# Five norms after a residual update: where the second spread, the eight scalings and the additions stand

## The chip, the cores and the metric

The kernel runs on one core of a Trainium2 chip, all in float32. The metric is the device time of one execution in microseconds. Engines are named as in the profile: PE (TensorE), PEld (its weight loads), DVE (VectorE), ACT (ScalarE), POOL (GpSimd), SP (SyncE, which here only issues DMAs; its queue is SPq).

## The reference, cut to what matters

Two transformer blocks run one after the other over 512 tokens of width 1024. Each sublayer ends in a normalized residual update, and the next sublayer begins with a norm of the updated residual:

```python
h = h + rmsnorm(mixed @ w_out[layer], ln_mix_post[layer])      # update
f = rmsnorm(h, ln_ffn_pre[layer])                              # norm behind it
f = (silu(f @ w_ffn_gate[layer]) * (f @ w_ffn_up[layer])) @ w_ffn_down[layer]
h = h + rmsnorm(f, ln_ffn_post[layer])                         # update; layer loop: norm behind it
...
x = x + gt1 * rmsnorm_2(y, p['g_post_mix'])                    # second block, gains and shifts
h = modulate(rmsnorm_2(x, p['g_pre_ffn']), sh2, sc2)           # from a modulation c @ w_mod
```

This pair (update, then norm) occurs five times; after the last update the result is only written out. The modulation rows `silu(c) @ w_mod` of the second block depend on no activation, so the kernel computes them in pieces ("fills") at places where PE would otherwise wait.

## The kernel before, in words

Activations lie feature-major: 1024 features are 8 chunks of 128 partitions x 512 tokens. `k.H` holds the residual, `j.src` the sublayer's output, A (and B) the normed input of the next sublayer. Each engine runs its own instruction list, written out in order by phase functions; semaphores join them. Nothing reorders at run time.

The five joint norms are the phases ffn_norm0 (at 216 us of the trace), layer_norm0 (618), ffn_norm1 (940), layer_norm1 (1342) and ffn_norm2 (2100). Each goes like this:

1. PE sums squares into column sums (L321). ACT takes the root (L398), DVE inverts it (L403), and PE spreads the inverse over 128 partitions into PSUM bank 1 (`spread_tensor`, L328: the first spread, four matrix products, eight records of 128x128 in the trace).
2. The sum of squares of the *updated* residual is put together from three sums (`joint_total_vector`, L551 to L555), so the second root (L560), its inverse (L403 again) and the second spread (L328 again, into bank 6) need not wait for the update itself.
3. The update, chunk by chunk: DVE scales the sublayer's output (`scale_update_vector`, L423), then chunk c is added to the residual: for chunks 0, 2, 3, 5, 6 on POOL (L443) through three temporaries in SBUF, for chunks 1, 4, 7 on DVE (L430) through a temporary in PSUM bank 7.
4. Each updated chunk is scaled by the second inverse (`scale_chunk_vector`, L498: the outputs). In layer_norm1 and ffn_norm2 ACT then adds a shift (L595). layer_norm0 makes two outputs, B and then A.

`JOINT_ORDER` is the list, written by hand, in which DVE mixes the scalings, its own additions and the outputs. `norm_phase` sets PE's order: first spread, second spread, then the parts of the fill.

The fill is, in four of the five phases, a piece of the modulation: `products` (L2704: 32 matrix products with a 2-column weight, 64 records of 256 columns, one piece of 1 MB weights in each of all four slots of the weight ring, each waited for before the first product), then ACT copies the rows (L2724) and PE turns them (L2712). In layer_norm0 it is the keys and values of the second memory projection (`keys`, `values`; L619 and L650).

SP loads weights into the ring of four slots (L115). A load into a slot waits until PE has counted the slot's earlier tile as used (`half_done`). So behind the four modulation tiles the next sublayer's first weights are requested only when `products` is done.

Behind the phase PE goes straight on (`Lead`, `phase.soft`) with the next sublayer: ffn_up (L2069, then L2128 for ffn_norm0 and ffn_norm1; L1783 for ffn_norm2) or an input projection (L641, L619). Its first products wait for the weights and for each output chunk (`normed`); its third product waits in `settle` until DVE, ACT and POOL have finished the phase. `wait_all_scaled` holds a product until bank 1 has been read by the last scaling.

Of the kernel before, what the change touches and what calls it, by code (L numbers as in the profile page):

```python
# [16 lines left out]
ALU = mybir.AluOpType  # L17
# [319 lines left out]
def load_power_table(k, act):  # L337
# [3 lines left out]

POOL_CHUNKS = (0, 2, 3, 5, 6)
# [3 lines left out]
JOINT_ORDER = (("scale", 0), ("invert", 0), ("scale", 1), ("scale", 2), ("add", 1), ("scale", 3), ("out", 0), ("out", 1),  # L346
               ("scale", 4), ("out", 2), ("scale", 5), ("add", 4), ("out", 3), ("scale", 6), ("scale", 7), ("out", 4),
               ("add", 7), ("out", 5), ("out", 6), ("out", 7))
# [3 lines left out]
class PostNorm:  # L352


    def __init__(self, k, src, gain, scratch, last=KD - 1):
        self.src, self.gain, self.last = src, gain, last
        self.acc, self.sq = view(k.M, scratch, S), view(k.M, scratch + S, 2, S)
        self.root = view(k.M, scratch + 3 * S, P)
        self.tmp = view(k.M, A_TMP, 3, S)
        self.sums, self.rstd = k.bank[SUM_BANK][:, 0:P], k.bank[POST_BANK]  # L360
        self.nth, k.posts = k.posts, k.posts + 1
        self.joint = None
        s = k.post_sems
        self.squared, self.added, self.summed, self.rooted, self.inverted, self.spread, self.scaled, self.moved, self.renewed = (
            s[x] for x in POST_SIGNALS)
# [45 lines left out]
def scale_update_vector(k, dve, j, c):  # L411

    if c in POOL_CHUNKS:
        n = POOL_CHUNKS.index(c)
        if n >= 3:
            dve.wait_ge(j.moved, len(POOL_CHUNKS) * j.nth + n - 2)
        out, done = j.tmp[:, n % 3, :], j.scaled
    else:
        n = VECTOR_CHUNKS.index(c)
        if n >= 1:  # L420
            dve.wait_ge(j.renewed, 2 * (len(VECTOR_CHUNKS) * j.nth + n))
        out, done = k.bank[TMP_BANK], j.renewed
    dve.scalar_tensor_tensor(out=out, in0=j.src[:, c, :], scalar=j.gain(c), in1=j.rstd, op0=ALU.mult, op1=ALU.mult).then_inc(done, 1)  # L423


def add_update_vector(k, dve, j, c):

    n = 2 * (len(VECTOR_CHUNKS) * j.nth + VECTOR_CHUNKS.index(c))
    dve.wait_ge(j.renewed, n + 1)
    dve.tensor_tensor(k.H[:, c, :], k.H[:, c, :], k.bank[TMP_BANK], ALU.add).then_inc(j.renewed, 1)  # L430
# [9 lines left out]
def update_pool(k, pool, j):  # L440
    for n, c in enumerate(POOL_CHUNKS):
        pool.wait_ge(j.scaled, len(POOL_CHUNKS) * j.nth + n + 1)
        pool.tensor_tensor(k.H[:, c, :], k.H[:, c, :], j.tmp[:, n % 3, :], ALU.add).then_inc(j.moved, 1)  # L443


def wait_all_scaled(eng, j):
    eng.wait_ge(j.renewed, 2 * (len(VECTOR_CHUNKS) * j.nth + len(VECTOR_CHUNKS) - 1) + 1)


def wait_updated(eng, j, c):  # L450
    if c in POOL_CHUNKS:
# [111 lines left out]
def joint_vector(k, dve, j):  # L563

    post = j.post
    invert_vector(k, dve, post)
    joint_total_vector(k, dve, j)
    dve.wait_ge(post.spread, post.nth + 1)
    waited = False
    for what, c in JOINT_ORDER:  # L570
        if what == "scale":
            scale_update_vector(k, dve, post, c)
        elif what == "add":
            add_update_vector(k, dve, post, c)
        elif what == "invert":
            invert_vector(k, dve, j)
        else:
            if not waited:
                dve.wait_ge(j.spread, j.nth + 1)
                waited = True  # L580
            wait_updated(dve, post, c)
            scale_chunk_vector(k, dve, j, c, j.outs[0])
    for out in j.outs[1:]:
        for c in range(KD):
            scale_chunk_vector(k, dve, j, c, out)


def shift_scalar(k, act, j, chunks=range(KD)):

    for gain, dst, shift in j.outs:  # L590
        if shift is None:
            continue
        for c in chunks:
# [60 lines left out]
def build(nc, a, out, stop=None, consts=None):  # L654
    k = Kit()
    k.a = a
    with ExitStack() as ctx:
# [23 lines left out]
        k.norms, k.sums, k.posts, k.outs = 0, 0, 0, 0  # L681
# [118 lines left out]
def norm_phase(k, name, pre, post, fills=None):  # L800
# [5 lines left out]
    def tensor(k, pe):  # L806
        spread_tensor(k, pe, post)
        spread_tensor(k, pe, pre)
        for part in parts:
            part(k, pe)  # L810

    def scalar(k, act):
# [36 lines left out]
def mem_projection(k, L):  # L849
# [1821 lines left out]
class Adaptive:  # L2671
# [1327 lines left out]
def second_block_phases(k, stop, out):  # L3999
# [22 lines left out]
    post = PostNorm(k, Y, lambda c: derived_col(k, "pf", c), A_SCR)  # L4022
# [122 lines left out]
```

## Time and profile before

| what | value |
|---|---|
| median of 3 runs | 2535.95 us (2533.66 to 2541.5) |
| profiled execution, its own time | 2539.48 us |
| its span | 2537.7 us |
| PE busy | 2412.0 us, 95% |
| DVE busy | 1644.3 us, 65% |
| ACT / POOL busy | 577.5 us, 23% / 180.3 us, 7% |
| mean granted clock of PE | 0.985 |

Times inside the trace are counted from the start of the span. The granted clock is the share of full speed that PE was given: 1 is 2.4 GHz and 0.5 is 1.2 GHz. The share of an engine's busy time says little here: the phases concerned are some 15 us each, in which PE stands still several times; what matters is what PE waits for there, and whether the stage behind is paced by PE.

### The profile page before, as it was taken

How to read it: one execution, taken by the hardware profiler on the slowest of the kernel's cores; microseconds unless marked ns; L12 is line 12 of the kernel's file. 1: busy time of each engine (PE TensorE's matmuls, PEld its weight loads, DVE VectorE, ACT ScalarE, POOL GpSimd, SP SyncE). 2: the span in 40 equal slices, each digit the busy share in tenths (PEclk: the TensorE clock that was granted, in tenths of full speed). 3: DMA queues.
4: the chain of work that ended last, by engine and by line, in shares of the span. 5: the costliest groups of instructions: out<-in, count | busy, mean ns of one | idle time of the engine just before them, and what ended most of it. 6: DMA issues, size and time to landing. Idle time of an engine off the chain costs nothing.

```text
span 2537.7 us, 48962 instructions
## 1 busy us (share of the span) xinstructions
PE 2412.0 (95%) x21192; PEld 1930.0 (76%) x21192; DVE 1644.3 (65%) x2861; ACT 577.5 (23%) x1086; POOL 180.3 (7%) x146
## 2 busy tenths in 40 slices
PE   8998999999999999999998989998888898999998
PEld 5945999988786448999884755457888746888887
DVE  5539999955444459999645564566656447777733
ACT  2122222110003421222101043224443322212101
POOL 0001111000000001110000000003322100000000
PEclk9999999999999999999999989999999999999999
DMA  5325767333221027765324202200000023223222
GB/s 173 125 83 149 167 166 173 80 85 112 84 84 35 1 67 184 173 154 129 96 82 152 68 17 64 59 1 3 4 4 4 26 95 116 91 76 100 63 77 76
DMA packets 253869, 221.97 MB, mean 87 GB/s; under 512 B 9671, under 2 KB 251752, under 8 KB 253656
## 3 DMA queue, kind: packets, MB, share of 16 engines
q1 hardware_dynamic: 232242, 197.78, 25.3%
q0 software_dynamic: 21120, 20.97, 5.7%
q8 instruction: 168, 2.75, 0.5%
q14 instruction: 45, 0.37, 0.0%
q10 hardware_dynamic: 294, 0.09, 0.0%
HBM read 216.71 MB, written 2.10 MB: 86 GB/s over the span
## 4 chain that ended last, share of the span: by engine, by line
PE 73%; DVE 19%; issue 4%; DMA 1%; SPq 1%; ACT 1%; POOL 0%; DVEq 0%; POOLq 0%; ACTq 0%
PE psum L2439 15%; PE psum L1783 11%; PE psum L619 7%; PE psum L3349 6%; PE psum L1450 5%; PE psum L1446 4%; PE psum L1228 4%; PE psum L2128 2%; PE psum L3904 2%; PE psum L2069 2%; DVE sbuf L2254 2%; DVE sbuf L2257 1%; DVE sbuf L2271 1%; DVE sbuf L2255 1%; DVE sbuf L2269 1%
## 5 line engine op out<-in xcount | busy, mean ns | idle before, releaser
L2128 PE MATMUL psum<-sbuf 128*128 128x128 f32 x3920 | 446.3, 276 | 4.0 <-DVE sbuf L2251 3.7
L2128 PEld LDWEIGHTS psum<-sbuf 128*128 128x128 f32 x3920 | 441.0, 192 | 9.3 <-issue 6.9
L2439 PE MATMUL psum<-sbuf 128*128 128x256 f32 x1716 | 371.0, 379 | 0.4 <-DVE sbuf L2467 0.4
L2439 PEld LDWEIGHTS psum<-sbuf 128*128 128x128 f32 x1716 | 325.9, 190 | 45.1 <-issue 0.7
L1783 PE MATMUL psum<-sbuf 128*128 128x256 f32 x1232 | 267.7, 381 | 3.7 <-DMA sbuf<-in_w_up_dram 3.7
L1783 PEld LDWEIGHTS psum<-sbuf 128*128 128x128 f32 x1232 | 235.1, 191 | 35.9 <-DMA sbuf<-in_w_up_dram 3.7
L3349 PE MATMUL psum<-sbuf 64*64 64x64 f32 (+1 forms) x5952 | 211.2, 224 | 33.5 <-DVE sbuf L3741 10.2
L3349 PEld LDWEIGHTS psum<-sbuf 64*64 64x64 f32 x5952 | 196.3, 136 | 45.3 <-issue 25.6
L619 PE MATMUL psum<-sbuf 128*128 128x512 f32 (+3 forms) x560 | 205.5, 524 | 0.3 <-issue 0.3
L619 PEld LDWEIGHTS psum<-sbuf 128*128 128x128 f32 (+2 forms) x560 | 104.5, 188 | 93.0 <-issue 87.0
L2491 DVE TENSOR_TENSOR sbuf<-sbuf,psum 128x256 f32<-128x256 f32 x84 | 33.8, 420 | 166.7 <-PE psum L2439 164.9
L443 POOL TENSOR_TENSOR sbuf<-sbuf 128x512 f32<-128x512 f32 x30 | 38.0, 1273 | 1399.3 <-DVE sbuf L423 1399.2
L2150 ACT ACTIVATE sbuf<-psum 128x896 f32<-128x896 f32 x80 | 73.1, 914 | 278.3 <-PE psum L2128 278.3
L1450 PE MATMUL psum<-sbuf 128*128 128x256 f32 (+2 forms) x536 | 122.3, 389 | 0.0
L1450 PEld LDWEIGHTS psum<-sbuf 128*128 128x128 f32 x536 | 99.1, 190 | 23.5 <-issue 3.2
L1228 PE MATMUL psum<-sbuf 128*128 128x512 f32 x256 | 115.7, 601 | 0.6 <-DVEq L728 0.6
L1446 PEld LDWEIGHTS psum<-sbuf 128*128 128x128 f32 x1008 | 113.8, 192 | 2.8 <-issue 2.4
L1446 PE MATMUL psum<-sbuf 128*128 128x128 f32 x1008 | 113.8, 275 | 0.0
L3806 POOL TENSOR_TENSOR sbuf<-sbuf 128x512 f32<-128x512 f32 x60 | 75.0, 1273 | 543.7 <-DVE sbuf L3730 513.3
L1867 DVE TENSOR_TENSOR sbuf<-sbuf,psum 128x256 f32<-128x256 f32 x154 | 59.6, 417 | 72.9 <-PE psum L1783 72.9
L1508 DVE TENSOR_TENSOR sbuf<-sbuf,psum 128x256 f32<-128x256 f32 (+1 forms) x119 | 53.4, 451 | 71.0 <-PE psum L1450 39.7
L1279 DVE TENSOR_REDUCE sbuf<-psum 128x1 f32<-128x256 f32 (+3 forms) x80 | 36.8, 460 | 83.3 <-PE psum L1164 47.2
(335 smaller groups left out, 3328.3 us busy)
## 6 DMA issues: line engine op xcount, KB each, us to landing
sbuf<-in_w_mod_dram SPq DMA_DIRECT2D x24, 1024.0 KB, 5.2
sbuf<-in_w_ffn_gate_dram SPq DMA_DIRECT2D x22, 1024.0 KB, 6.7
sbuf<-in_w_ffn_up_dram SPq DMA_DIRECT2D x22, 1024.0 KB, 7.1
sbuf<-in_w_ffn_down_dram SPq DMA_DIRECT2D x32, 704.0 KB, 6.0
sbuf<-in_w_up_dram SPq DMA_DIRECT2D x22, 1024.0 KB, 7.3
sbuf<-in_w_out_dram SPq DMA_DIRECT2D x12, 1024.0 KB, 6.8
sbuf<-in_w_in_dram SPq DMA_DIRECT2D x12, 1024.0 KB, 5.7
sbuf<-in_w_down_dram SPq DMA_DIRECT2D x16, 704.0 KB, 6.0
```

What stands on the lines that cost most here:

```text
L619: mm = pe.matmul(bank, w[:, q, c0:c0 + m], rhs(k0 + q), start=start and q == 0, stop=stop and q == kc - 1)
L1228: mm = pe.matmul(bank_of(b), tiles[b // 2][:, q, (b % 2) * P:(b % 2) * P + P], MIX[:, q, :], start=q == 0, stop=q == KD - 1)
L1446: mm = pe.matmul(self.bank(p)[:, t * P:(t + 1) * P], x[:, q, :], w[:, q, :], start=q == 0, stop=q == 3)
L1450: mm = pe.matmul(self.bank(p)[:, c0:c1], w[:, q, :], x[:, q, :], start=q == 0, stop=q == 3)
L1508: dve.tensor_tensor(out, base, flat(self.bank(p)), ALU.add).then_inc(self.added, 1)
L1783: mm = pe.matmul(bank, w[:, q, :], rhs[:, q, :], start=q == 0, stop=q == 3)
L1867: dve.tensor_tensor(out, base, bank_of(u, p, t), ALU.add).then_inc(s["added"], 1)
L2128: mm = pe.matmul(k.psum[:, at:at + P], weights(g, m, p, q), moving(m, p, q), start=q == 0 and p in (1, 2) and m in (1, 2, 5, 3), stop=q == ...
L2150: act.activation(hold(g, to), pair(pair_of(g, m)), ACT.Copy).then_inc(s["copied"], 1)
L2439: mm = pe.matmul(bank_of(g, p), wt[:, q, :], rhs_of[p][:, q, :], start=q == 0, stop=q == UNITS - 1)
L3349: mm = pe.matmul(out[h], lhsT[h], rhs[h], start=start, stop=stop)
L3806: pool.tensor_tensor(split(LOFF[lv]), split(GB[g % 2][:, :, 0, :]), both_level(lv), ALU.mult).then_inc(sems["loff"], 1)
```

## The change

- The norm phases put the first part of the fill between the two spreads (`norm_phase`); for that the memory projection's keys are split in two parts, the first of them in bank 3, since bank 2 is still being read.
- DVE does the eight update scalings in a row (with the second inversion after the first of them), into five temporaries in SBUF instead of three, and then the outputs. `JOINT_ORDER` is gone.
- In the five joint norms all eight additions are done by POOL. The final update (`final=True`) keeps five on POOL and three on DVE.
- ACT does the modulation's row copy before all eight shifts instead of between the fourth and the fifth.
- `wait_all_scaled` now counts the scalings themselves.

```diff
-JOINT_ORDER = (("scale", 0), ("invert", 0), ("scale", 1), ("scale", 2), ("add", 1), ("scale", 3), ("out", 0), ("out", 1),
...
+TMPS = 5
...
-    def __init__(self, k, src, gain, scratch, last=KD - 1):
+    def __init__(self, k, src, gain, scratch, last=KD - 1, final=False):
...
-        self.tmp = view(k.M, A_TMP, 3, S)
+        self.pooled = POOL_CHUNKS if final else tuple(range(KD))
+        self.moved_before, k.moved_chunks = k.moved_chunks, k.moved_chunks + len(self.pooled)
+        self.tmp = view(k.M, A_TMP, TMPS, S)
...
 def scale_update_vector(k, dve, j, c):
-    if c in POOL_CHUNKS:
-        n = POOL_CHUNKS.index(c)
-        if n >= 3:
-            dve.wait_ge(j.moved, len(POOL_CHUNKS) * j.nth + n - 2)
-        out, done = j.tmp[:, n % 3, :], j.scaled
+    if c in j.pooled:
+        n = j.pooled.index(c)
+        if n >= TMPS:
+            dve.wait_ge(j.moved, j.moved_before + n - TMPS + 1)
+        out, done = j.tmp[:, n % TMPS, :], j.scaled
...
 def update_pool(k, pool, j):
-    for n, c in enumerate(POOL_CHUNKS):
-        pool.wait_ge(j.scaled, len(POOL_CHUNKS) * j.nth + n + 1)
-        pool.tensor_tensor(k.H[:, c, :], k.H[:, c, :], j.tmp[:, n % 3, :], ALU.add).then_inc(j.moved, 1)
+    for n, c in enumerate(j.pooled):
+        pool.wait_ge(j.scaled, j.moved_before + n + 1)
+        pool.tensor_tensor(k.H[:, c, :], k.H[:, c, :], j.tmp[:, n % TMPS, :], ALU.add).then_inc(j.moved, 1)
...
 def wait_all_scaled(eng, j):
-    eng.wait_ge(j.renewed, 2 * (len(VECTOR_CHUNKS) * j.nth + len(VECTOR_CHUNKS) - 1) + 1)
+    eng.wait_ge(j.scaled, j.moved_before + KD)
...
 def joint_vector(k, dve, j):
     dve.wait_ge(post.spread, post.nth + 1)
-    waited = False
-    for what, c in JOINT_ORDER:
...
-            wait_updated(dve, post, c)
-            scale_chunk_vector(k, dve, j, c, j.outs[0])
-    for out in j.outs[1:]:
-        for c in range(KD):
+    scale_update_vector(k, dve, post, 0)
+    invert_vector(k, dve, j)
+    for c in range(1, KD):
+        scale_update_vector(k, dve, post, c)
+    dve.wait_ge(j.spread, j.nth + 1)
+    for out in j.outs:
+        for c in range(KD):
+            wait_updated(dve, post, c)
             scale_chunk_vector(k, dve, j, c, out)
...
 def norm_phase(k, name, pre, post, fills=None):
     def tensor(k, pe):
         spread_tensor(k, pe, post)
+        for part in parts[:1]:
+            part(k, pe)
         spread_tensor(k, pe, pre)
-        for part in parts:
+        for part in parts[1:]:
             part(k, pe)
     def scalar(k, act):
...
-        shift_scalar(k, act, pre, range(0, 4))
         if fills and fills.scalar:
             fills.scalar(k, act)
-        shift_scalar(k, act, pre, range(4, KD))
+        shift_scalar(k, act, pre)
...
 def mem_projection(k, L):
     def keys(k, pe):
-        wk = k.pe_stream.take(KD, 256)
-        for b in range(2):
-            block_feature(pe, k.bank[2 + b][:, :NM], wk, b * P, P, lambda q: MN[:, q, :], KD).then_inc(k.half_done, 1)
+        k.mem_keys = k.pe_stream.take(KD, 256)
+        block_feature(pe, k.bank[3][:, :NM], k.mem_keys, 0, P, lambda q: MN[:, q, :], KD).then_inc(k.half_done, 1)
+
+    def more_keys(k, pe):
+        block_feature(pe, k.bank[2][:, :NM], k.mem_keys, P, P, lambda q: MN[:, q, :], KD).then_inc(k.half_done, 1)
...
-        self.rows = view(k.M, A_TMP + 3 * S, 256)
+        self.rows = view(k.M, A_TMP + TMPS * S, 256)
...
-    post = PostNorm(k, Y, lambda c: derived_col(k, "pf", c), A_SCR)
+    post = PostNorm(k, Y, lambda c: derived_col(k, "pf", c), A_SCR, final=True)
```

PE's list in ffn_norm0, before (L321 sums squares, L328 the two spreads, L2704 and L2712 the fill, L2069 the next sublayer's first unit):

```order
L321 MATMUL psum<-sbuf 32x128 x28
L328 MATMUL psum<-sbuf 128x128 x8
L2704 MATMUL psum<-sbuf 2x256 x32
L2712 MATMUL psum<-sbuf 128x2 x8
L2069 MATMUL psum<-sbuf 128x256 x56
```

and of the same place now (the file's lines have moved: L2699 and L2707 are the fill, L2064 the first unit):

```order
L321 MATMUL psum<-sbuf 32x128 x28
L328 MATMUL psum<-sbuf 128x128 x4
L2699 MATMUL psum<-sbuf 2x256 x32
L328 MATMUL psum<-sbuf 128x128 x4
L2707 MATMUL psum<-sbuf 128x2 x8
L2064 MATMUL psum<-sbuf 128x256 x56
```

The 32 products have moved in front of the second spread; ffn_norm1, layer_norm1 and ffn_norm2 change in the same way.

PE's list in layer_norm0, before (L619 keys, L650 values, L641 the next projection's first block):

```order
L328 MATMUL psum<-sbuf 128x128 x8
L619 MATMUL psum<-sbuf 128x256 x16
L650 MATMUL psum<-sbuf 128x256 x16
L641 MATMUL psum<-sbuf 128x512 x8
```

and now (L611 keys, L642 values, L633 the first block):

```order
L328 MATMUL psum<-sbuf 128x128 x4
L611 MATMUL psum<-sbuf 128x256 x8
L328 MATMUL psum<-sbuf 128x128 x4
L611 MATMUL psum<-sbuf 128x256 x8
L642 MATMUL psum<-sbuf 128x256 x16
L633 MATMUL psum<-sbuf 128x512 x8
```

Half of the keys have moved in front of the second spread.

DVE's list in ffn_norm0, before (L423 scalings, L403 the second inversion, L430 additions, L498 outputs):

```order
L423 SCALAR_TENSOR_TENSOR sbuf<-sbuf,psum 128x512
L403 RECIPROCAL sbuf<-sbuf 128x128
L423 SCALAR_TENSOR_TENSOR psum<-sbuf,psum 128x512
L423 SCALAR_TENSOR_TENSOR sbuf<-sbuf,psum 128x512
L430 TENSOR_TENSOR sbuf<-sbuf,psum 128x512
L423 SCALAR_TENSOR_TENSOR sbuf<-sbuf,psum 128x512
L498 SCALAR_TENSOR_TENSOR sbuf<-sbuf,psum 128x512 x2
L423 SCALAR_TENSOR_TENSOR psum<-sbuf,psum 128x512
L498 SCALAR_TENSOR_TENSOR sbuf<-sbuf,psum 128x512
```

and now, to the end of the norm:

```order
L423 SCALAR_TENSOR_TENSOR sbuf<-sbuf,psum 128x512
L403 RECIPROCAL sbuf<-sbuf 128x128
L423 SCALAR_TENSOR_TENSOR sbuf<-sbuf,psum 128x512 x7
L498 SCALAR_TENSOR_TENSOR sbuf<-sbuf,psum 128x512 x8
```

The three additions have left DVE, and no output stands ahead of a scaling any more.

## Rows read from the trace of the kernel before

**Rows 1.** Page, part 4: the chain that ended last, by engine.

```profile
PE 73%; DVE 19%; issue 4%; DMA 1%; SPq 1%; ACT 1%; POOL 0%; DVEq 0%; POOLq 0%; ACTq 0%
```

**Rows 2.** Waits, 205 to 246 us: total us, times, longest us.

```profile
PE psum L2069 <- DMA sbuf<-in_w_ffn_gate_dram: 4.6, 1, 4.6
PE psum L328 <- DVE sbuf L403: 2.1, 1, 2.1
```

**Rows 3.** Chain in order of time, 200 to 480 us: start us, us, what.

```profile
222.24 5.26 PE psum L2704 x64
227.50 5.44 DMA sbuf<-in_w_ffn_gate_dram
232.99 25.96 PE psum L2069 x112
```

**Rows 4.** Stretches: busy us (count) of PE, PEld, DVE, ACT, POOL; clock, DMA.

```profile
222.40:225.80 3.40, 3.40 (x39) 1.34 (x35) 3.40 (x6) 0.00 (x0) 2.48 (x2) 0.50 0.02 5
625.20:628.60 3.40, 3.40 (x11) 2.66 (x10) 3.40 (x7) 0.00 (x0) 2.53 (x2) 0.50 0.00 0
1359.70:1365.80 6.10, 6.10 (x8) 2.48 (x9) 5.46 (x5) 0.44 (x1) 0.00 (x0) 0.50 1.10 350
1566.30:1570.00 3.70, 3.67 (x72) 1.96 (x76) 0.55 (x2) 0.63 (x1) 0.00 (x0) 1.00 0.00 0
```

**Rows 5.** Timeline, ffn_norm0: start us, us, engine, line, operation; idle before.

```profile
214.53 0.37 SPq L115 DMA_DIRECT2D sbuf<-in_w_mod_dram  x1
217.85 1.16 PE L328 MATMUL psum<-sbuf 128*128 128x128 f32 x8
219.42 0.74 DVE L423 SCALAR_TENSOR_TENSOR sbuf<-sbuf,psum 128x512 f32<-128x512 f32 x1
220.08 0.95 DVE L403 RECIPROCAL sbuf<-sbuf 128x128 f32<-128x128 f32 x1
220.34 1.27 POOL L443 TENSOR_TENSOR sbuf<-sbuf 128x512 f32<-128x512 f32 x1 [219.89 <-DVE sbuf L423]
230.56 2.06 DVE L498 SCALAR_TENSOR_TENSOR sbuf<-sbuf,psum 128x512 f32<-128x512 f32 x3
233.39 1.23 DVE L2308 TENSOR_TENSOR sbuf<-sbuf 128x1024 f32<-128x1024 f32 x1 [0.22 <-issue]
```

**Rows 6.** DMA issues, 205 to 245 us: KB each, median us to landing.

```profile
sbuf<-in_w_mod_dram SPq DMA_DIRECT2D x1, 1024.0 KB, 5.2
```

**Rows 7.** Timeline, 1560 to 1572 us: the fill's products in another phase.

```profile
1566.33 3.63 PE L2704 MATMUL psum<-sbuf 128*2 128x256 f32 x64 [0.37 <-issue]
```

**Rows 8.** Line L443, whole trace: duration ns min/median/max.

```profile
L443 POOL TENSOR_TENSOR sbuf<-sbuf x30: 1258/1274/1286, 220.3 to 2529.4; 128x512 f32<-128x512 f32 x30
```

**Rows 9.** Waits of DVE, 233 to 262 us, then 956.8 to 985.

```profile
DVE sbuf L2203 <- PE psum L2069: 3.2, 4, 1.3
...
DVE sbuf L2203 <- PE psum L2069: 3.0, 4, 1.3
```

**Rows 10.** Timeline, layer_norm0.

```profile
620.95 1.16 PE L328 MATMUL psum<-sbuf 128*128 128x128 f32 x8
625.18 8.76 PE L619 MATMUL psum<-sbuf 128*128 128x256 f32 x32
633.66 7.32 DVE L498 SCALAR_TENSOR_TENSOR sbuf<-sbuf,psum 128x512 f32<-128x512 f32 x11
633.77 7.07 PE L650 MATMUL psum<-sbuf 128*128 128x256 f32 x32
```

**Rows 11.** Timeline of SP's queue, 1310 to 1346 us.

```profile
1327.66 9.87 SPq L115 DMA_DIRECT2D sbuf<-in_w_mod_dram  x4
```

**Rows 12.** Timeline, the fill's products in ffn_norm1, layer_norm1, ffn_norm2.

```profile
946.12 5.25 PE L2704 MATMUL psum<-sbuf 128*2 128x256 f32 x64
...
1349.03 5.18 PE L2704 MATMUL psum<-sbuf 128*2 128x256 f32 x64
...
2106.25 5.32 PE L2704 MATMUL psum<-sbuf 128*2 128x256 f32 x64
```

More of the change, by code:

```diff
@@ L345 @@
                 ("scale", 6), ("scale", 7), ("add", 7))
-JOINT_ORDER = (("scale", 0), ("invert", 0), ("scale", 1), ("scale", 2), ("add", 1), ("scale", 3), ("out", 0), ("out", 1),
-               ("scale", 4), ("out", 2), ("scale", 5), ("add", 4), ("out", 3), ("scale", 6), ("scale", 7), ("out", 4),
-               ("add", 7), ("out", 5), ("out", 6), ("out", 7))
 TMP_BANK, POST_BANK, JOINT_BANK, PRE_BANK, SUM_BANK = 7, 1, 2, 6, 7
 class PostNorm:
-    def __init__(self, k, src, gain, scratch, last=KD - 1):
+    def __init__(self, k, src, gain, scratch, last=KD - 1, final=False):
         self.src, self.gain, self.last = src, gain, last
@@ L420, in scale_update_vector @@
         if n >= 1:
-            dve.wait_ge(j.renewed, 2 * (len(VECTOR_CHUNKS) * j.nth + n))
+            dve.wait_ge(j.renewed, 2 * n)
         out, done = k.bank[TMP_BANK], j.renewed
@@ L426, in add_update_vector @@
 def add_update_vector(k, dve, j, c):
-    n = 2 * (len(VECTOR_CHUNKS) * j.nth + VECTOR_CHUNKS.index(c))
+    n = 2 * VECTOR_CHUNKS.index(c)
     dve.wait_ge(j.renewed, n + 1)
@@ L568, in joint_vector, with shift_scalar @@
     dve.wait_ge(post.spread, post.nth + 1)
-    waited = False
-    for what, c in JOINT_ORDER:
[L571 to L580, printed above, removed]
+    scale_update_vector(k, dve, post, 0)
[5 more added lines that the diff above has]
+        for c in range(KD):
             wait_updated(dve, post, c)
-            scale_chunk_vector(k, dve, j, c, j.outs[0])
-    for out in j.outs[1:]:
-        for c in range(KD):
             scale_chunk_vector(k, dve, j, c, out)
-def shift_scalar(k, act, j, chunks=range(KD)):
+def shift_scalar(k, act, j):
     for gain, dst, shift in j.outs:
@@ L592, in shift_scalar @@
             continue
-        for c in chunks:
+        for c in range(KD):
             act.wait_ge(j.scaled, j.shifted + c + 1)
@@ L680, in build @@
         k.dve_steps, k.act_steps = sem("dve_steps"), sem("act_steps")
-        k.norms, k.sums, k.posts, k.outs = 0, 0, 0, 0
+        k.norms, k.sums, k.posts, k.outs, k.moved_chunks = 0, 0, 0, 0, 0
         k.norm_sems = {s: sem(f"norm_{s}") for s in NORM_SIGNALS}
@@ L873, in vector @@
             dst = KM[:, b, :] if b < 2 else VM[:, b - 2, :]
-            dve.tensor_copy(dst, k.bank[2 + b][:, :NM])
-    return Phase(f"mem_projection{L}", sync=sync, tensor=[keys, values, None], vector=vector)
+            dve.tensor_copy(dst, k.bank[(3, 2, 4, 5)[b]][:, :NM])
+    return Phase(f"mem_projection{L}", sync=sync, tensor=[keys, more_keys, values], vector=vector)
 def beside(phase, other, at_step):
```

6 lines of the change are left out of this document (3 added, 3 removed).

## The prediction, made before the change was run

> **What bounds the kernel now.** I read the chain of waits of the whole page first. Nearly three quarters of it is PE, and POOL has no share [rows 1]. So a change to the norms pays where PE stands still in them, and only if the stage behind is paced by PE. Next come the waits around ffn_norm0 (one of five such phases; the pattern repeats in all). PE waits twice: 2.1 us for the second inverse between the two spreads, and 4.6 us for the next sublayer's first weights [rows 2]. The chain in order of time says how these hang together: the fill's 64 product records (5.26 us) start behind the second spread, their end releases the load of in_w_ffn_gate (5.44 us), and its landing starts the next 26 us of PE [rows 3]. So the start of `products` sets the start of the next sublayer, one load later. DVE's outputs are not what is late there: the last three begin at 230.56 and end at 232.62 [rows 5], PE starts at 232.99 [rows 3].
>
> The stretches with the granted clock add the third piece. After the 2.1 us in which PE stands still the clock falls to 0.50 (1.2 GHz) from 222.4 to 225.8, while the products run [rows 4]. In another phase the same 64 records, entered from a busy PE, take 3.63 us [rows 7] at clock 1.00 [rows 4]. Half speed costs 1.7 us of the 5.3.
>
> **ffn_norm0, step by step.** The first spread ends at 217.85 + 1.16 = 219.0 [rows 5]. Now the products stand behind it, but they want all four weight pieces, and the last is requested at 214.53 [rows 5] and takes 5.2 us [rows 6]: 219.7. PE then waits 0.7 instead of 2.1 us, so I take the full clock: 219.75 + 3.63 = 223.4, before 222.24 + 5.26 = 227.5. The load, and with it the first block of ffn_up, comes 4.1 us earlier, about 228.9.
>
> Is anything else late then? DVE scales from 219.42. Its scalings follow each other by 0.66 us (three operations of this size in 2.06 with 0.74 for the last [rows 5]), and the inversion adds 0.87. Eight end at 219.42 + 8 x 0.66 + 0.87 = 225.6. The second spread is issued behind the products: 223.4 + 1.2 = 224.6, in time. The first four outputs, which the first block needs, are done by 225.6 + 4 x 0.66 = 228.3, before the weights.
>
> POOL now adds eight chunks at 1.27 us [rows 8]. The first starts at 220.34; the second waits for its scaling, which comes behind the inversion, until about 221.9; the last ends at 221.9 + 7 x 1.27 = 230.8. With five temporaries scaling 5 needs addition 0 (221.6), well before. So the last output starts at 230.8, where before it started at 230.56 + 2 x 0.66 = 231.9: DVE is done 1.1 us earlier and waits for POOL some 0.6 us. The small modulation operations behind it take as long as before, so the phase closes at about 232.3 (before, L2308 behind it began at 233.39 [rows 5]). PE reaches `settle` at its third product, behind 16 records of 0.215 us at full clock (32 in 7.07, the last 0.2 of which nothing follows [rows 10]): 228.9 + 3.4 = 232.3 at the earliest, so nothing is held.
>
> DVE then counts as well, since the sums and combinations of ffn_up keep it busy for most of the stage. Its 1.1 us would cap the gain, but it waits 3.2 us for PE inside the first unit [rows 9], which disappears as PE comes earlier: 1.1 + 3.2 = 4.3, above PE's 4.1. So 4.1 us.
>
> **ffn_norm1 and ffn_norm2.** The products end at 946.12 + 5.25 = 951.37 and 2106.25 + 5.32 = 2111.57 [rows 12]; by the same steps 4.0 us earlier each. In ffn_norm1 DVE's cap is 1.1 + 3.0 [rows 9] = 4.1. In ffn_norm2 the outputs pass through ACT; ACT has copied the modulation rows before the first output is there, so moving that copy in front of the shifts costs nothing; should the products be late, all eight shifts wait behind it. Together 8.0 us.
>
> **layer_norm1.** Its four pieces are requested by 1327.66 + 9.87 = 1337.5 [rows 11], long before. The products start after first spread: 1349.03 [rows 12] less the second spread (1.2) and the wait (2.1) is 1345.75; plus 3.63 is 1349.4, before 1354.2. 4.8 us; if the weights held it as in the others, 4.0.
>
> **layer_norm0.** The fill is keys and values. Its weights are there, since PE goes straight into them at 625.18 [rows 10]. They start right behind the first spread, 620.95 + 1.16 = 622.1 [rows 10], instead of behind the second. Half of the keys, 16 records of 0.215, take 3.45 us and fill the 2.1 us; the second spread still stands in front of the rest. The wait is saved (2.1), and the half-clock stretch of 3.4 us that follows it [rows 4] costs 1.7 less. PE ends 640.84 - 3.7 = 637.1. Output B must be complete by then: the last addition moves with the phase to 633.9, the last B output ends at 634.6. 3.7 us. (Before, B's last output was the third of the eleven that begin at 633.66 [rows 10].)
>
> **Additions on POOL at nothing?** The three additions and the PSUM scalings leave DVE; POOL's five more additions lie beside DVE's scalings and outputs, and only the 0.6 us above is uncovered. POOL's next work, the weight transfers of ffn_up, is queued behind them, but the phase's end holds it anyway. Not shown by this trace are eight additions without a gap; the bounds are the fastest and slowest of 30, 1258 and 1286 ns [rows 8], many of them beside a busy DVE, and twice that if the engines shut each other out. I take 1.27.
>
> The Trainium skill (SBUF — State Buffer, "SBUF: two separate sides") speaks against such additions: GpSimd and VectorE share a pair of ports as an exclusive lock, which a VectorE operation with two SBUF inputs takes while GpSimd reads SBUF, and the other blocks for the whole instruction. L423 and L498 read one input from SBUF and one from PSUM [rows 5], so by this rule nothing blocks either; with the inverse in SBUF it would be the case of twice the time.
>
> **Sum.** 4.1 + 3.7 + 4.0 + 4.8 + 4.0 = 20.6 us. One deduction: PE stands still before each next sublayer as now, and restarts at half clock. In layer_norm1 that stretch already lasts over 6.1 us [rows 4], twice the 3.4 of the others. Where it falls depends on the new starts; a long one more costs 1.7. I deduct one: 18.9. Against the profiled execution's own 2539.5 that is 2520.6; it lies 3.5 above the median of 2535.95, from which I forecast 2517.
>
> The final phase keeps its order; its two waits for free temporaries are gone, but they held nothing. The first memory projection only swaps banks. Both zero.
>
> **Rivals.**
> - *The clock stays low.* The products still fall into half clock in all five phases: PE does have waits around the column sums too. For it: five falls out of five now. Against it: these waits are there now, and the clock stood at full until the 2.1 us came on top. Price 5 x 1.7 = 8.5: 2517 + 8.5 = 2525.5.
> - *DVE paces ffn_up after all.* If the 3 us waits inside the first unit do not shrink with PE, the two ffn_up stages gain only DVE's 1.1: 2 x 3.0 less, 2523. For it: behind the first unit DVE works almost without a gap. Against: these waits name PE as what ended them.
> - *The early load is hidden anyway or the time is given back later.* The next sublayer starts early, and a transfer or a wait behind it takes the microseconds back in most phases: 2533. Against: the next sublayer's loads are all released by PE's progress and shift with it.
> - *Slower: GpSimd's additions become the bound.* If an addition takes 2.54 us beside VectorE, the last one ends at 220.3 + 8 x 2.54 = 240.7, the phase closes at 242.2, and `settle` holds PE, which before reached its third product at 232.99 + 3.4 + 1.7 = 238.1 (eight records at half clock, eight at full): +4.1. The same in ffn_norm1 and ffn_norm2; layer_norm0's last B output comes at 644.5 against a start at 640.9: +3.6; layer_norm1's shifts end about when PE wants the last chunk: 0. In all +16: 2552. It decides from about 2.0 us per addition. Against: 1286 ns is the slowest of thirty.
>
> **How the numbers follow.** Forecast 0.62, low clock 0.14, DVE pacing 0.10, given back 0.09, slower 0.05. The likeliest alone spans 2511 to 2521: 20.6, plus 1.7 if layer_norm1's long stretch becomes short, from a start 2.3 below the median (2533.66), down to two more long stretches above. The range takes in the low clock and DVE pacing with a further 4 us for both falling together: 2510 to 2530. About 0.3%, 7.6 us, is what a measurement of this kernel can tell from no change. The first three cases are faster (0.86, less 0.02 for the ones that fall short): 0.84; within 0.3% the fourth and those 0.02: 0.11; slower 0.05.
>
> **What would show it.** Right: the wait before the second spread gone and the products at about 3.6 us with clock 1.00; the load of ffn_gate released near 223.4 and PE starting ffn_up near 229; L443 still at 1.27 us, eight in a row; DVE's waits for L2069 gone. Wrong: products of 5.3 us at 0.50; L443 above 1.3 us, or DVE's outputs waiting for POOL by more than 1 us each phase; PE held at its third product; ffn_up's start early but its end not.

## The result and the profile after

The changed kernel takes 2516.3 us (median of 4 runs, 2513.96 to 2525.05) beside 2536.6 us of the kernel before on the same chip: a ratio of 0.9928, 95% interval 0.9913 to 0.9942. Run again beside later experiments (6 runs) it took 2518.8, ratio 0.9929 (0.9916 to 0.9942). Against 2537 that is 18.0 us less. 2517 was forecast.

The profiled execution has a span of 2512.2 us against 2537.7. In the chain of the whole page the shares hardly move (compare [rows 1]): the change shortens stretches, it does not change what bounds the kernel.

```profile
PE 74%; DVE 18%; issue 4%; DMA 1%; ACT 1%; POOL 0%; SPq 0%; DVEq 0%; POOLq 0%; ACTq 0%
```

PE's waits from 205 to 246 us, to be read beside [rows 2] (L2064 is the old L2069, L2699 the old L2704): the 2.1 us for the second inverse are gone, the products wait 0.7 for their last weight piece instead, and the wait for the next weights is 0.6 shorter.

```profile
PE psum L2064 <- DMA sbuf<-in_w_ffn_gate_dram: 4.0, 1, 4.0
PE psum L2699 <- DMA sbuf<-in_w_mod_dram: 0.7, 1, 0.7
```

The timeline of ffn_norm0 (start, us, engine, line, operation; in brackets the idle time before it) answers [rows 5]. The whole phase began 0.32 us earlier than before (first root, L398, at 216.12 instead of 216.44), so times are best read from there.

```profile
217.53 1.16 PE L328 MATMUL psum<-sbuf 128*128 128x128 f32 x8
219.37 3.63 PE L2699 MATMUL psum<-sbuf 128*2 128x256 f32 x64 [0.68 <-DMA sbuf<-in_w_mod_dram]
220.02 9.98 POOL L443 TENSOR_TENSOR sbuf<-sbuf 128x512 f32<-128x512 f32 x8 [219.57 <-DVE sbuf L423]
220.63 4.60 DVE L423 SCALAR_TENSOR_TENSOR sbuf<-sbuf,psum 128x512 f32<-128x512 f32 x7
222.93 1.16 PE L328 MATMUL psum<-sbuf 128*128 128x128 f32 x8
223.01 0.37 SPq L115 DMA_DIRECT2D sbuf<-in_w_ffn_gate_dram  x1
225.14 4.69 DVE L498 SCALAR_TENSOR_TENSOR sbuf<-sbuf,psum 128x512 f32<-128x512 f32 x7
228.27 2.85 PE L2064 MATMUL psum<-sbuf 128*128 128x256 f32 x8 [3.96 <-DMA sbuf<-in_w_ffn_gate_dram]
230.03 0.75 DVE L498 SCALAR_TENSOR_TENSOR sbuf<-sbuf,psum 128x512 f32<-128x512 f32 x1 [0.20 <-POOL sbuf L443]
231.56 1.23 DVE L2303 TENSOR_TENSOR sbuf<-sbuf 128x1024 f32<-128x1024 f32 x1 [0.22 <-issue]
```

The products stand between the two spreads and take 3.63 us instead of the 5.26 of [rows 3]. The load is requested at 223.01, and PE starts ffn_up at 228.27, 4.4 us ahead of its old place when both are counted from the root (12.15 us behind it instead of 16.55). GpSimd's eight additions follow each other by 1.25 us, VectorE waits 0.20 us for the last, and its first operation of ffn_up comes 15.4 us behind the root instead of 16.95.

Stretches with the granted clock (columns as in [rows 4]): 1.00 (2.4 GHz) over the products and over the keys of layer_norm0, where before 3.4 us of each ran at 0.50; the half speed after the wait for the weights is still there.

```profile
219.40:222.90 3.50, 3.50 (x64) 1.56 (x64) 3.50 (x6) 0.23 (x1) 2.83 (x3) 1.00 0.02 5
229.40:232.60 3.20, 3.05 (x8) 1.97 (x7) 2.75 (x9) 0.38 (x1) 0.60 (x1) 0.50 1.10 349
618.00:625.00 7.00, 7.00 (x38) 6.28 (x37) 6.97 (x13) 0.40 (x1) 5.77 (x5) 1.00 0.00 0
```

VectorE's waits for PE in the first units of ffn_up, 225 to 300 us and then 940 to 1010 us, once each, shrank but did not vanish (they were 3.2 and 3.0 in [rows 9]):

```profile
DVE sbuf L2198 <- PE psum L2064: 1.0, 1, 1.0
...
DVE sbuf L2198 <- PE psum L2064: 1.2, 1, 1.2
```

layer_norm0 (against [rows 10]): half of the keys, second spread, the rest, all at full speed, and PE goes on into the next projection 17.5 us behind its root instead of 21.6.

```profile
617.67 3.62 PE L611 MATMUL psum<-sbuf 128*128 128x256 f32 x16
621.12 1.05 PE L328 MATMUL psum<-sbuf 128*128 128x128 f32 x8
622.01 3.62 PE L611 MATMUL psum<-sbuf 128*128 128x256 f32 x16
625.47 7.07 PE L642 MATMUL psum<-sbuf 128*128 128x256 f32 x32
632.80 1.53 PE L633 MATMUL psum<-sbuf 128*128 128x512 f32 x3 [0.26 <-DVE sbuf L498]
```

Cut at the roots of the five norms, with the last stage ending at the root of the final update, and compared stage by stage in us (one profile each; the second of the changed kernel from its later runs):

| from root of | before | after | after, again |
|---|---|---|---|
| ffn_norm0 | 403.1 | 399.1 | 399.5 |
| layer_norm0 | 320.8 | 315.1 | 315.1 |
| ffn_norm1 | 402.8 | 399.3 | 399.5 |
| layer_norm1 | 757.3 | 748.1 | 753.5 |
| ffn_norm2 | 420.2 | 417.5 | 416.0 |
| five stages | 2304.2 | 2279.1 | 2283.6 |

### The profile page after: what moved, and what is told of

Its sections match the earlier page's. It is cut to its first block, busy times and chain, and to the rows that moved or that the text cites. A ratio compares the mean times of both kernels' runs of the same rounds, so it can differ in the third digit from the quotient of the medians.

```text
span 2512.2 us, 48962 instructions
## 1 busy us (share of the span) xinstructions
PE 2401.6 (96%) x21192; PEld 1928.1 (77%) x21192; DVE 1635.1 (65%) x2846; ACT 577.2 (23%) x1086; POOL 197.2 (8%) x161
## 4 chain that ended last, share of the span: by engine, by line
PE 74%; DVE 18%; issue 4%; DMA 1%; ACT 1%; POOL 0%; SPq 0%; DVEq 0%; POOLq 0%; ACTq 0%
PE psum L2434 15%; PE psum L1778 11%; PE psum L611 8%; PE psum L3344 6%; PE psum L1445 5%; PE psum L1441 4%; PE psum L1223 4%; PE psum L2123 2%; PE psum L3899 2%; PE psum L2064 2%; DVE sbuf L2249 2%; DVE sbuf L2252 1%; DVE sbuf L2266 1%; DVE sbuf L2250 1%; DVE sbuf L2264 1%
## 5 line engine op out<-in xcount | busy, mean ns | idle before, releaser
L611 PE MATMUL psum<-sbuf 128*128 128x512 f32 (+3 forms) x560 | 204.0, 521 | 0.3 <-issue 0.3
L611 PEld LDWEIGHTS psum<-sbuf 128*128 128x128 f32 (+2 forms) x560 | 103.3, 186 | 92.4 <-issue 87.0
L443 POOL TENSOR_TENSOR sbuf<-sbuf 128x512 f32<-128x512 f32 x45 | 56.0, 1277 | 1373.1 <-DVE sbuf L423 1372.8
L3801 POOL TENSOR_TENSOR sbuf<-sbuf 128x512 f32<-128x512 f32 x60 | 74.9, 1270 | 535.9 <-DVE sbuf L3725 505.4
```

The source lines that it names most:

```text
L611: mm = pe.matmul(bank, w[:, q, c0:c0 + m], rhs(k0 + q), start=start and q == 0, stop=stop and q == kc - 1)
L3801: pool.tensor_tensor(split(LOFF[lv]), split(GB[g % 2][:, :, 0, :]), both_level(lv), ALU.mult).then_inc(sems["loff"], 1)
```

## Experiments

The theory: the early products open the gain, in full-clock time; in the two ffn stages VectorE sets the length, so its half of the change is needed as well. Rivals: one half does it alone; the clock does it; GpSimd's share costs or gains by itself. A stage below is named after the norm it begins with; the ffn stages are those of ffn_norm0 and ffn_norm1.

**The changed kernel again**, for the runs below.

> The changed kernel once more, unaltered, beside the next three on one chip. All theories expect a ratio of 0.993 to the kernel before, 2518 to 2521 us where that takes 2538.

Measured: 2518.8, ratio 0.9929, as told above. The fill's first part runs at full speed in all five phases of this profile too.

**TensorE's and ScalarE's order alone.**

```diff
         spread_tensor(k, pe, post)
+        for part in parts[:1]:
+            part(k, pe)
         spread_tensor(k, pe, pre)
-        for part in parts:
+        for part in parts[1:]:
             part(k, pe)
...  (keys in two parts, copy of the rows ahead of the shifts; VectorE and GpSimd as before)
```

> The kernel before with only TensorE's and ScalarE's order of the change: the fill's first part in front of the second spread, the keys split in two, the modulation rows copied ahead of the shifts. VectorE and GpSimd keep the old order and the old division of the additions (3 and 5). Theory: the order on TensorE opens the gain, but VectorE's order has to deliver. The products take 3.6 us and the first weights land some 4 us earlier, near 229, as in the changed kernel; but VectorE's first output now waits for a second spread that comes near 224 instead of 222, its last one ends at about 234 instead of 232.6, and TensorE's first block, which takes the outputs in their order, stops for the last ones. Each ffn stage then gains 1 to 3 us instead of 4, layer_norm0 some 3.5 (its fill covers the outputs), layer_norm1 1 to 3: about 2526 us against 2536.5 (2522 to 2530). Rival: the order on TensorE is everything, 2517 as with the whole change. Second rival: it brings nothing without the other half, 2535 or more.

Measured: 2522.6 us, ratio 0.9941 (0.9929 to 0.9953), 15 us less than before. Its ffn_norm0 (root at 218.04), from the timeline:

```profile
226.04 1.41 DVE L498 SCALAR_TENSOR_TENSOR sbuf<-sbuf,psum 128x512 f32<-128x512 f32 x2 [0.92 <-PE psum L328]
...
230.40 9.92 PE L2072 MATMUL psum<-sbuf 128*128 128x256 f32 x34 [4.17 <-DMA sbuf<-in_w_ffn_gate_dram]
...
236.00 1.23 DVE L2311 TENSOR_TENSOR sbuf<-sbuf 128x1024 f32<-128x1024 f32 x1 [0.22 <-issue]
```

PE starts ffn_up 12.4 us behind the root, as in the changed kernel. But VectorE, in its old order, meets the later second spread and waits 0.92 us, and its first operation of ffn_up comes 18.0 us behind the root, 2.5 later than after the whole change. The ffn stages take 401.0 us each: 2.1 and 1.9 us gained, where the whole change gains 4.0 and 3.5. layer_norm0 (316.8), layer_norm1 (749.4) and ffn_norm2 (416.9) lie near the changed kernel's. The theory held for the ffn stages and layer_norm0. It missed layer_norm1, which gained 8 us in this profile where 1 to 3 were expected, and with it the total: 15 us where about 10 were expected. And the first block did not stop for outputs, as I had thought; VectorE was late afterwards.

**VectorE's and GpSimd's half alone.** Scalings in a row, five buffers, all additions on GpSimd, with the old `tensor` of the norm phase (`for part in parts` behind both spreads) and the old place of the copy.

> The other half alone: eight scalings in a row into five buffers and all additions on GpSimd, while TensorE and ScalarE keep the order of the kernel before (both spreads, then the fill). Theory: the products still start behind the second spread, at half clock, and release the weights when they did before; VectorE ends 1 to 2 us earlier and nothing waits for that: 2535 us, 0 to 3 us under the kernel before. Rival: VectorE's 1.1 us per phase reach the end of the ffn stages, which VectorE paces: 5 to 6 us, 2531. Second rival: eight additions in a row on GpSimd cost time by themselves: 2538 or more.

Measured: 2537.1 us (11 runs), ratio 0.9998 (0.9990 to 1.0007): nothing. VectorE reaches ffn_up 1.5 us earlier, at 15.5 us behind the root, and waits longer for PE (225 to 300 us; 3.2 before, and in ffn_norm1's stage 5.1 for 3.0). The two stages take 402.4 and 404.2 us:

```profile
DVE sbuf L2207 <- PE psum L2073: 3.7, 4, 1.3
```

So the two halves do not simply add: 15 and 0.5 us apart, 18 together. The totals alone do not show that, since the intervals of TensorE's order alone and of the whole change overlap (0.9929 to 0.9953, 0.9913 to 0.9942). The ffn stages do: 401.0 and 401.0 us with the one half, 402.4 and 404.2 with the other, 399.1 to 399.5 with both, 403.1 and 402.8 with neither.

In this profile the products ran at 0.50 in only two of the four phases that have them, after the same wait of 2.1 us each time. The first lines are ffn_norm0 and ffn_norm1, the other two their clock:

```profile
224.23 3.63 PE L2708 MATMUL psum<-sbuf 128*2 128x256 f32 x64
...
946.31 4.62 PE L2708 MATMUL psum<-sbuf 128*2 128x256 f32 x64
```

```profile
224.30:227.80 3.50, 3.50 (x64) 1.50 (x64) 3.50 (x7) 0.00 (x0) 3.50 (x4) 1.00 0.02 5
945.00:948.40 3.40, 3.40 (x30) 1.79 (x33) 3.40 (x7) 0.00 (x0) 3.33 (x4) 0.50 0.02 5
```

The wait does not make the clock fall every time.

**The gap filled.** Two unread matmuls between the spreads of the kernel before.

```diff
         spread_tensor(k, pe, post)
+        for _ in range(2):
+            pe.matmul(k.bank[0][:, :], k.ident, k.M[:, O_CST:O_CST + 512], start=True, stop=True)
         spread_tensor(k, pe, pre)
```

> The kernel before with two matmuls of 128 x 512 that nobody reads put between the two spreads, where TensorE stands still for 2.1 us; nothing else is changed. Theory: the fall of the clock to 0.50 over the fill comes from this wait alone. With some 1.7 us of work in it the products run at 1.00 and take 3.6 instead of 5.3 us, the first weights land 1.7 us earlier, in five phases: 2528 us (2526 to 2532). Rival: the clock falls for another reason (the column sums with their waits ahead), the products stay at 5.3 us, and nothing changes: 2536.5. It separates the 1.7 us of the clock from the 2.1 us of the wait in each term of the sum.

Measured: 2532.9 us (12 runs), ratio 0.9983 (0.9975 to 0.9992): half of what was expected. Timeline and one stretch of ffn_norm0 (root at 217.64):

```profile
222.28 1.16 PE L328 MATMUL psum<-sbuf 128*128 128x128 f32 x8 [0.36 <-DVE sbuf L403]
223.37 3.64 PE L2706 MATMUL psum<-sbuf 128*2 128x256 f32 x64
...
232.42 5.76 PE L2071 MATMUL psum<-sbuf 128*128 128x256 f32 x14 [4.55 <-DMA sbuf<-in_w_ffn_gate_dram]
```

```profile
230.70:237.40 6.70, 4.98 (x12) 3.99 (x13) 6.45 (x14) 0.38 (x1) 0.57 (x1) 0.50 1.10 352
```

The products run at 1.00 in all four phases, and PE starts the next sublayer 14.8 us behind the root instead of 16.5. But the half-speed stretch that follows the landing is 6.8 us here where it was 3.4, in three of the four, and in the ffn stages VectorE still comes as late as before (16.9 us). The 1.7 us of the clock exist where the prediction looked; of five times that, about half is lost again behind it. The longer stretch and VectorE are what the profile shows there; how the loss divides between them is not shown.

**The wait for the weights filled.** The changed kernel with four unread matmuls of the same kind behind the fill, in the four phases with that wait.

```diff
         for part in parts[1:]:
             part(k, pe)
+        if name != "layer_norm0":
+            for _ in range(4):
+                pe.matmul(k.bank[0][:, :], k.ident, k.M[:, O_CST:O_CST + 512], start=True, stop=True)
```

> The changed kernel with four matmuls of 128 x 512 that nobody reads put behind the fill of ffn_norm0, ffn_norm1, layer_norm1 and ffn_norm2, where TensorE stands still for 3.9 to 4.2 us until the next sublayer's first weights land. Theory: the half clock of the stretches that follow (229.3, 942.6, 1342.0 and 2089.5 us in the changed kernel) comes from that wait; about 3.4 us of work in it keeps the clock at 1.00 and each next sublayer gains 1.7 us, ffn_norm2 up to 3.4: 2508 us against 2516 (2506 to 2512). Rival: these stretches are not on the path, since the first block then stops for VectorE's last outputs (the last one of ffn_norm0 ends at 230.8, the weights land at 228.3) and for the end of the phase: 2515 to 2517. Second rival: the added work runs past the landing or collides with the outputs: 2518 or more.

Measured: 2520.7 us (6 runs), ratio 0.9931 (0.9919 to 0.9943): no gain over the changed kernel. All four half-speed stretches are gone, but (ffn_norm0, root at 218.25):

```profile
230.63 1.99 PE L2067 MATMUL psum<-sbuf 128*128 128x256 f32 x8 [0.53 <-DMA sbuf<-in_w_ffn_gate_dram]
...
233.65 6.53 PE L2067 MATMUL psum<-sbuf 128*128 128x256 f32 x29 [1.03 <-DMA sbuf<-in_w_ffn_up_dram]
```

At full speed the first block takes 2.0 us instead of 2.85 and then waits 1.0 us for the second load. The rival held in the ffn stages (398.7 and 399.4 us). Behind ffn_norm2 the stage took 415.6 us, where two profiles of the changed kernel have 417.5 and 416.0, too little to be seen in the total. No version tried beats the changed kernel.

**VectorE delayed.** Five more operations, with results that nobody reads, of VectorE behind the outputs of the changed kernel.

```diff
+    for n in range(TMPS):
+        dve.scalar_tensor_tensor(out=post.tmp[:, n, :], in0=k.H[:, n, :], scalar=post.gain(n), in1=j.rstd, ...)
```

> The changed kernel with five more VectorE operations of 128 x 512 (3.3 us) behind the outputs of each joint norm, written to words that nobody reads. It asks which stages VectorE paces. Theory: ffn_norm0 and ffn_norm1 lead into stages that VectorE paces; there the 3.3 us come on top but for the 1.0 and 1.2 us that VectorE now waits for TensorE in the first units: 2 to 3 us each, 4 to 6 together, while layer_norm0, layer_norm1 and ffn_norm2, where TensorE paces what follows, pay 0 to 1 each: 2523 to 2527 us against 2519. Rival: TensorE paces everywhere, nothing changes: 2519. Second rival: VectorE paces all five, 15 us: 2534.

Measured: 2526.1 us, ratio 0.9953 (0.9940 to 0.9965), 6 to 7 above the changed kernel. In ffn_norm0 (root at 216.44):

```profile
231.02 3.38 DVE L579 SCALAR_TENSOR_TENSOR sbuf<-sbuf,psum 128x512 f32<-128x512 f32 x5
235.03 5.32 PE L2066 MATMUL psum<-sbuf 128*128 128x256 f32 x22 [0.79 <-DVEq L722]
235.17 1.23 DVE L2305 TENSOR_TENSOR sbuf<-sbuf 128x1024 f32<-128x1024 f32 x1 [0.22 <-issue]
```

The ffn stages take 401.8 and 401.7 us, 2.2 to 2.7 more; ffn_norm2's 417.4 and layer_norm1's 750.3 lie where the changed kernel's two profiles do. The delay also holds PE at the end of the phase, by 0.79 us (the second line), which is less than the stage lost. layer_norm0's 318.3 has two half-speed stretches (6.8 us together, worth at most 3.4) that the changed kernel's profiles have not. The theory held for the ffn stages; the 3.2 us of layer_norm0 also stand in the total, and it does not explain them.

**The old division of the additions** in the changed kernel: five on GpSimd, three on VectorE.

```diff
-        self.pooled = POOL_CHUNKS if final else tuple(range(KD))
+        self.pooled = POOL_CHUNKS
...
-    for c in range(1, KD):
-        scale_update_vector(k, dve, post, c)
+    for what, c in UPDATE_ORDER[1:]:
+        (scale_update_vector if what == "scale" else add_update_vector)(k, dve, post, c)
```

> The changed kernel with the old division of the additions: chunks 1, 4 and 7 are scaled into PSUM and added by VectorE, five chunks go to GpSimd; all eight scalings and VectorE's three additions still stand in a row ahead of the outputs, and TensorE's order is the changed one. It prices the words all additions on GpSimd by themselves. Theory: VectorE does three operations of 0.6 us more per norm, the wait for GpSimd of 0.2 us goes, so its first operation of the next stage comes 1.5 us later, near 16.9 us behind the root instead of 15.4. In the two ffn stages its wait of 1.0 to 1.2 us for TensorE absorbs most of that: 0.3 to 0.6 us each, 1 us in all, ratio 0.993 to 0.994, 2519 to 2522 us. Rival: the division is what VectorE's half of the change is worth, and it comes out as the kernel with TensorE's order alone, 2 us more in each ffn stage: 2523, ratio 0.9945 or more. Second rival: GpSimd was late, and five additions are better than eight: ratio below 0.992.

Measured: 2523.2 us, ratio 0.9946 (0.9931 to 0.9960). The interval holds the theory's value and the rival's. The profile decides for the ffn stages: 400.1 and 400.0 us, 0.5 to 1.0 above the changed kernel and 1.0 below TensorE's order alone. VectorE (root at 219.24) reaches ffn_up at 17.1 us, 1.6 later, and waits for PE no more:

```profile
230.20 5.35 DVE L498 SCALAR_TENSOR_TENSOR sbuf<-sbuf,psum 128x512 f32<-128x512 f32 x8
...
236.31 1.23 DVE L2303 TENSOR_TENSOR sbuf<-sbuf 128x1024 f32<-128x1024 f32 x1 [0.22 <-issue]
```

The profiled execution is a long one of this kernel (2528.4 us). Its stage of layer_norm1 takes 757.4 us, with a stretch of 30 us at half speed far from the change; that such stretches make the rest of the median's difference is likely, not shown:

```profile
1465.00:1494.50 29.50, 29.04 (x71) 14.83 (x70) 19.11 (x40) 12.99 (x25) 0.00 (x0) 0.50 0.00 1
```

**The additions twice**, the slower rival made real.

```diff
         pool.wait_ge(j.scaled, j.moved_before + n + 1)
+        if len(j.pooled) == KD:
+            if j.moved_before + n:
+                pool.wait_ge(k.twice, j.moved_before + n)
+            pool.tensor_tensor(view(k.M, A_TMP + TMPS * S + 256, S), k.H[:, c, :], j.tmp[:, n % TMPS, :], ALU.add).then_inc(k.twice, 1)
         pool.tensor_tensor(k.H[:, c, :], k.H[:, c, :], j.tmp[:, n % TMPS, :], ALU.add).then_inc(j.moved, 1)
```

> The changed kernel with each of the eight additions on GpSimd done twice, once into words that nobody reads: 2.5 us per chunk instead of 1.25. It is the prediction's slower rival made real. By the prediction's rule (slower from about 2.0 us per addition, at 2.54 us 16 us above the kernel before): 2552 against 2536. By what the runs since have shown, that VectorE paces the ffn stages and that its last outputs wait for GpSimd: the last addition of ffn_norm0 ends near 240 instead of 230, VectorE's work of the next stage begins some 9 us later and nothing makes it up: 7 to 9 us in each of the five phases, 2553 to 2561 (36 to 45 above the changed kernel). Rival: slack behind the norms takes up half of it, 2535.

Measured: 2552.8 us, ratio 1.0063 (1.0050 to 1.0076). The prediction had 2552; the theory of 2553 to 2561 is missed by a little. ffn_norm0 (root at 216.54), the last addition and the last output; below, from the waits, PE held at the end of the phase:

```profile
238.82 1.27 POOL L447 TENSOR_TENSOR sbuf<-sbuf 128x512 f32<-128x512 f32 x1
240.12 0.75 DVE L502 SCALAR_TENSOR_TENSOR sbuf<-sbuf,psum 128x512 f32<-128x512 f32 x1 [1.70 <-POOL sbuf L447]
```

```profile
PE psum L2069 <- DVEq L725: 5.3, 1, 5.3
```

The last output begins at 240.1 (predicted 240.7) and PE is held at `settle`. By stage the sum was better than its parts: against before, +5.6, -2.7, +6.0, -1.7 and +5.6 us, where the prediction had +4 for ffn_norm0, ffn_norm1 and ffn_norm2, +3.6 for layer_norm0 and 0 for layer_norm1. Errors of both signs cancelled.

**Both operands in SBUF.** The same is done to the outputs; this kernel leaves out the multiplication by the inverse root.

```diff
-    dve.scalar_tensor_tensor(out=out, in0=j.src[:, c, :], scalar=j.gain(c), in1=j.rstd, op0=ALU.mult, op1=ALU.mult).then_inc(done, 1)
+    in1 = k.means[:, 0:1].broadcast_to([P, S]) if len(j.pooled) == KD else j.rstd
+    dve.scalar_tensor_tensor(out=out, in0=j.src[:, c, :], scalar=j.gain(c), in1=in1, op0=ALU.mult, op1=ALU.mult).then_inc(done, 1)
```

> The changed kernel with the second operand of VectorE's scalings and outputs in the joint norms read from SBUF (a constant column) instead of from PSUM; the multiplication by the inverse root is left out by that. It asks whether GpSimd's additions and VectorE's operations shut each other out. If a VectorE operation with two SBUF inputs and a GpSimd operation block each other for their whole length, as the Trainium skill says (SBUF - State Buffer, section on the two separate sides of the SBUF), 16 operations of 0.65 us and eight of 1.25 us stand one behind the other: 20 us instead of 11, the pitch of the additions rises to 1.9 us or more, the last output of ffn_norm0 comes near 240 and the time near 2550. If they do not: pitch 1.25 us and 2514 to 2521 us. If they only share bandwidth: a pitch between, 1.4 to 1.7 us.

Measured: 2545.5 us, one run; what is read here are the durations. Timeline of ffn_norm0, then the durations (ns, min/median/max) of the additions' and the scalings' lines over the whole trace:

```profile
223.31 10.24 DVE L424 SCALAR_TENSOR_TENSOR sbuf<-sbuf 128x512 f32<-128x512 f32 x7
224.61 11.73 POOL L444 TENSOR_TENSOR sbuf<-sbuf 128x512 f32<-128x512 f32 x7 [0.63 <-DVE sbuf L424]
```

```profile
L444 POOL TENSOR_TENSOR sbuf<-sbuf x45: 1262/1705/1716, 222.7 to 2535.3; 128x512 f32<-128x512 f32 x45
...
L424 DVE SCALAR_TENSOR_TENSOR sbuf<-sbuf x40: 740/1745/1759, 221.8 to 2118.0; 128x512 f32<-128x512 f32 x40
```

Seven additions in 11.73 us are 1.68 us each instead of 1.25, and VectorE's operation grows from 0.74 to 1.75 us: one of each per 1.68 us. By the bounds set beforehand, 1.68 lies in the case of a shared bandwidth (1.4 to 1.7). Single operations speak for turns:

```profile
226.29 1.71 POOL L444 TENSOR_TENSOR sbuf<-sbuf 128x512 f32<-128x512 f32 x1
226.80 1.75 DVE L424 SCALAR_TENSOR_TENSOR sbuf<-sbuf 128x512 f32<-128x512 f32 x1
```

The VectorE operation that begins inside an addition (ending at 228.00) ends 0.55 us behind it, at 228.55, and so do its neighbours; the next addition, begun at 227.96, ends 1.1 us behind that. Each seems to stand still while the other works. The pair takes less than the 1.9 us of one whole operation behind the other; some 0.2 us of it still overlaps.

## Why the prediction was right

**Five starts.** From root to the next sublayer's first matmul the profile gained 4.4 us in ffn_norm0, 4.0 in layer_norm0, 4.1 in ffn_norm1, 5.0 in layer_norm1 and 4.1 in ffn_norm2; predicted were 4.1, 3.7, 4.0, 4.8 and 4.0. The steps under them came out too (predicted in brackets; the phase began 0.32 us earlier in this trace): products 3.63 us at 1.00, request 223.0 (223.4), PE at 228.3 (228.9), last output begins at 230.0 (230.8), VectorE's next work at 231.6 (232.3). So VectorE is done 1.5 us earlier, not 1.1, and it waits for GpSimd 0.2 us, not 0.6.

**What VectorE makes of it.** The prediction gave VectorE's cap in the ffn stages as 4.3 and 4.1 us, just above PE's gain, because its waits for PE would disappear. They did not quite: 1.0 and 1.2 us stay, so the cap is what decides. It can be read off all the kernels. Take the time from the root to VectorE's first operation of ffn_up (128x1024), add what VectorE then waits for other engines in the next 70 us, and take the sum from the ffn_norm0 stage; the last column is what is left (all in us):

| kernel | first op | waits | stage | rest |
|---|---|---|---|---|
| before | 16.95 | 3.2 | 403.1 | 383.0 |
| VectorE's half alone | 15.46 | 3.9 | 402.4 | 383.1 |
| gap filled | 16.94 | 2.4 | 402.3 | 383.0 |
| TensorE's order alone | 17.95 | 0.4 | 401.0 | 382.6 |
| changed | 15.43 | 1.0 | 399.1 | 382.7 |
| wait filled | 15.46 | 0.6 | 398.7 | 382.7 |
| old division | 17.07 | 0.4 | 400.1 | 382.6 |
| VectorE delayed | 18.73 | 0.4 | 401.8 | 382.7 |
| additions twice | 25.10 | 0.9 | 408.7 | 382.7 |
| both in SBUF | 22.83 | 0.4 | 405.8 | 382.6 |

The rest is the same within 0.5 us over ten kernels whose PE starts between 12 and 17 us behind the root. PE's earlier start counts there only as a shorter wait of VectorE. So the gain is 1.5 us of VectorE and 2.2 of its waits: 3.7 of the 4.0 that the stage gained, where 4.1 was forecast. The rival in which VectorE paces ffn_up was thus half true, and its price small because the same change made VectorE earlier.

**The clock.** The deduction of 1.7 us, for one long half-speed stretch more, was the weakest term. All stretches at 0.50 sum to 76.1 us of the span before, 57.4 and 71.9 in the two profiles of the changed kernel (mean clock 0.985, 0.989, 0.986). The five of 3.4 us over the fills are gone, as predicted. The others sum to 59.0 us before: they lost 1.6 us in one profile and grew by 12.9 in the other, where the deduction counts 3.4 more. A stretch costs at most half its length; those behind the wait for the weights could be removed without a gain (the wait filled).

In the changed kernel layer_norm1's stretch became shorter, ffn_norm2's longer in one profile and not in the other, ffn_norm0's longer in that other, and layer_norm0's stage lost one at 861 us that none of the norms touches: its stage takes 315.1 us in both profiles without such a stretch and 316.8 in three kernels that start as early (TensorE's order alone, the wait filled, the old division) and have one of 3.4 us near 855.

With the profile of 57.4 the span fell by 25.5 us, with that of 71.9 by 19.5. The starts were right within 0.3 us; the stages behind them were not: layer_norm0 gained 5.7 us where 3.7 were forecast, layer_norm1 9.2 and 3.8 for 4.8, ffn_norm2 2.7 and 4.2 for 4.0. That the sum fell on the median is in part luck; the stretches were not foreseen. Why the clock falls after one wait of 2.1 us and not after another stays open.

**The rivals.** The low clock is excluded by the products' 3.63 us in all four phases that have them and the full-speed keys in layer_norm0; time given back behind the starts by the stages, all five of which are shorter in both profiles. For the slower one the place (the last outputs wait for GpSimd, PE is held at `settle`) and the total were met at 2552.8. What then sets the length of the ffn stages is VectorE's late start rather than PE's hold (25.10 + 0.9 + 382.7 in the table), and the distribution over the phases was not met, so that total is partly luck as well.

**VectorE's and GpSimd's ports.** The argument for pricing the additions at nothing was right: with one VectorE operand in PSUM eight additions in a row keep 1.25 us beside a busy VectorE. The Trainium skill (SBUF — State Buffer, "SBUF: two separate sides") says of a VectorE operation with two SBUF inputs and a GpSimd operation that reads SBUF that whichever starts first has the shared ports for the whole instruction, and the other is blocked. With both operands in SBUF the trace agrees that they take turns, but a pair takes 1.68 us and not the 1.91 of 0.66 and 1.25 one behind the other. The prediction's "twice the time" was too much: an addition takes 1.34 times as long.

## What to carry to other kernels

When a fill in front of a dependent step starts the next load earlier, ask separately of each stage behind it which engine sets its length: add that engine's first start and its own waits, and see whether the stage minus this sum is constant. Two halves of a change need not add up: here one opens a wait of VectorE that the other closes. Microseconds won from the clock in one place may be given back in the next stretch, so do not count them twice, and keep the second operand of VectorE in PSUM while GpSimd adds.

## What the runs showed that was not expected

- A fall of the granted clock is not bound to one wait: after the same 2.1 us the products ran at 0.50 in four phases of four before and in two of four with VectorE's half alone.
- Work put in a gap to hold the clock (3.7 us of unread matmuls) did hold it at 1.00 in all four phases, and bought nothing, since the second weight load (landing 1.0 us after the first block was done) and VectorE came next.
- One VectorE operation and one addition on GpSimd of 128x512, all operands in SBUF, take 1.68 us together, by turns; with one VectorE operand in PSUM they take 0.66 and 1.25 us side by side.
